# A decoder layer with 32 experts: other sizes of the weight buffers, another order of the weight transfers, and a gather over whole chunks

**Trace summary.** How to read it: one execution, slowest core, us unless ns; L and a number is a source line. 1 busy time by engine, 2 the same in 40 slices (tenths; PEclk the granted TensorE clock), 3 DMA queues, 4 the chain that set the end, 5 groups by cost and what they waited for, 6 DMA issues and landing times.

```text
span 1467.8 us, 21257 instructions
## 1 busy us (share of the span) xinstructions
PE 1291.9 (88%) x6911; PEld 584.0 (40%) x6912; DVE 500.2 (34%) x1080; ACT 234.1 (16%) x527; POOL 40.4 (3%) x69
## 2 busy tenths in 40 slices
PE   4997999997897898777998998777989999999997
PEld 2664666664535233122433333122432443332342
DVE  2245877875325313211323123111221312211323
ACT  1122333331500011100111000000000110100101
POOL 2002000000200000000000000000000000000000
PEclk9999999998997999989999999889989999999999
DMA  8105111210350699999999999999999999999946
GB/s 296 41 19 177 32 34 40 57 33 15 126 222 8 232 409 421 420 420 419 416 403 419 419 419 418 421 421 418 419 419 413 420 416 420 419 421 420 400 193 235
DMA packets 100604, 431.80 MB, mean 294 GB/s; under 512 B 21178, under 2 KB 29685, under 8 KB 67796
## 3 DMA queue, kind: packets, MB, share of 16 engines
q1 hardware_dynamic: 99166, 429.36, 72.7%
q0 software_dynamic: 784, 1.46, 0.4%
q10 hardware_dynamic: 622, 0.59, 0.1%
HBM read 429.51 MB, written 2.23 MB: 294 GB/s over the span
## 4 chain that ended last, share of the span: by engine, by line
PE 55%; DMA 23%; SPq 10%; DVE 4%; issue 3%; ACT 2%; DVEq 2%; ACTq 1%
PE bank L510 51%; DMA arena<-in_w_gate_up_dram 22%; SPq L336 9%; PE bank L513 4%; DVE arena L1309 1%; ACT arena L1072 1%; SPq L362 1%; DMA arena<-in_w_in_dram 1%; DVEq L1589 1%; DMA arena<-in_conv_w_dram 1%; DVE arena L1312 0%; DVE m L1517 0%; DVE s L1559 0%; DVE arena L1552 0%; DVEq L1516 0%
## 5 line engine op out<-in xcount | busy, mean ns | idle before, releaser
L510 PE MATMUL bank<-arena 128*64 128x512 f32 (+12 forms) x6008 | 1179.0, 543 | 118.4 <-DMA arena<-in_w_gate_up_dram 67.1
L510 PEld LDWEIGHTS bank<-arena 128*64 128x64 f32 (+5 forms) x6008 | 486.5, 149 | 771.4 <-issue 546.3
L1312 DVE TENSOR_SCALAR arena<-bank 128x512 f32<-128x512 f32 (+3 forms) x94 | 63.0, 671 | 686.1 <-PE bank L510 676.5
L1072 ACT ACTIVATE arena<-bank 128x384 f32<-128x384 f32 (+3 forms) x246 | 114.7, 487 | 416.2 <-PE bank L513 212.3
L513 PE MATMUL bank<-cst,arena 128*128 128x128 f32 (+5 forms) x593 | 96.3, 291 | 38.8 <-DMA arena<-in_conv_w_dram 12.7
L1278 ACT ACTIVATE arena<-arena 128x512 f32<-128x512 f32 x36 | 22.7, 629 | 546.9 <-DVE arena L1312 546.9
L513 PEld LDWEIGHTS bank<-cst,arena 128*128 128x128 f32 (+5 forms) x593 | 68.3, 146 | 85.7 <-issue 54.4
L1309 DVE TENSOR_TENSOR arena<-arena,bank 128x512 f32<-128x512 f32 (+2 forms) x116 | 72.4, 677 | 20.8 <-PE bank L510 20.3
L1559 DVE TENSOR_REDUCE s<-arena 128x8 f32<-128x512 f32 x64 | 43.9, 686 | 44.9 <-ACT arena L1203 40.8
L1552 DVE SCALAR_TENSOR_TENSOR arena<-arena,cw 128x256 f32<-128x256 f32 x128 | 58.0, 493 | 1.8 <-issue 1.4
L1203 ACT ACTIVATE arena<-bank 128x512 f32<-128x512 f32 x64 | 38.2, 597 | 90.3 <-PE bank L510 90.3
(11 more groups left out here) (178 smaller groups left out, 288.4 us busy)
## 6 DMA issues: line engine op xcount, KB each, us to landing
arena<-in_w_gate_up_dram SPq DMA_DIRECT2D x64, 2048.0 KB, 20.4
arena<-in_w_gate_up_dram SPq DMA_DIRECT2D x128, 1024.0 KB, 22.8
arena<-in_w_down_dram SPq DMA_DIRECT2D x128, 1024.0 KB, 21.8
arena<-in_cache_kv_latent_dram SPq DMA_DIRECT2D x64, 128.0 KB, 2.0
arena<-in_w_in_dram SPq DMA_DIRECT2D x2, 2048.0 KB, 18.4
arena<-in_w_out_dram SPq DMA_DIRECT2D x1, 4096.0 KB, 13.5
arena<-in_w_in_dram SPq DMA_DIRECT2D x2, 1344.0 KB, 10.2
arena<-in_w_uq_dram SPq DMA_DIRECT2D x1, 1152.0 KB, 7.1
```

Source lines behind the costliest of these rows:

```text
L510: return pe.matmul(out, lhsT, rhs, start=a, stop=b)
L1072: return act.activation(out, in_, ACT.Copy)
L1312: return dve.tensor_scalar(out, a, s1, s2, op0, op1) if s2 is not None else dve.tensor_scalar(out, a, s1, None, op0)
```

**Old kernel.**

| what | value |
|---|---|
| time, median of 3 runs | 1472.07 us (1469.53 to 1473.15) |
| the profiled execution, its own time | 1469.61 us |
| its span | 1467.8 us |
| TensorE matmul busy | 1291.9 us, 88% |
| HBM read | 429.51 MB |
| gate_up and down weights | 64 transfers of 2048 KB and 256 of 1024 KB, all issued at line 336 |
| chain that ended last | PE 55%, DMA 23%, SyncE's queue 10% |
| mean granted TensorE clock | 0.956 |

**Computes.**

```python
logits = (xt @ w_router).astype(jnp.float32) + b_router      # xt: 320 x 1024
top_logit, top_expert = lax.top_k(logits, TOP_K)             # 4 of 32
gates = jax.nn.softmax(top_logit, axis=-1)
...
def expert_block(args):
    xb, e = args
    gu = xb @ w_gate_up[e] + b_gate_up[e]                    # w_gate_up[e]: 1024 x 2048, 8 MB
    gate = jnp.minimum(gu[:, :D_EXPERT], SWIGLU_LIMIT)
    up = jnp.clip(gu[:, D_EXPERT:], -SWIGLU_LIMIT, SWIGLU_LIMIT)
    h = (up + 1.0) * gate * jax.nn.sigmoid(SWIGLU_ALPHA * gate)
    return h @ w_down[e] + b_down[e]                         # w_down[e]: 1024 x 1024, 4 MB
...
return jnp.einsum('tkd,tk->td', y_assign.reshape(n_tok, TOP_K, D_MODEL), gates.astype(xt.dtype))
```

**Modification.** It does three things. The place for odd experts grows from two to three 2 MB parts (rows 0 to 5), which start 6 MB before the end of an arena of the same kind; an expert's parts are now three of 2 MB, two of 1 MB for rows 6 and 7, and four of 1 MB for down. The tables that routing needs late (bdn, GT, posT and others) move out of that place, so that expert 1's first three parts are issued once the router's logits are done (route_mm, root), ahead of the token table; after the table, expert 2's first three parts are issued (as item 0 uses up its rows), and then the rest of expert 1. In the gather the third chunk of tokens is a 128-row matmul with a zeroed lower half, where it was 64 rows, and the transposes of the second item's h stand inside the gather, ahead of its last quarter.

```diff
-PARTS = [R_GU, R_GU + 8192, R_DN, ARENA_W - 8192]
+R_ODD = R_W + 10432
+ARENA_W = R_ODD + 6 * 2048
...
+            def weights(e, part):
+
+                if part < 3:
+                    at, arrived = R_GU + 4096 * part, f"gu_in{part}"
+                    if e[1]:
+                        at, arrived = R_ODD + 4096 * part, f"gu_odd{part}"
+                    size, k, src = 4096, 2, w_gate_up[0, bass.ds(e[0], 1), 256 * part:256 * part + 256]
+                elif part < 5:
+                    row = 128 * (part + 3)
+                    at, arrived = R_GU + 2048 * (part + 3), f"gu_in{part}"
+                    size, k, src = 2048, 1, w_gate_up[0, bass.ds(e[0], 1), row:row + 128]
+                else:
+                    u = part - 5
+                    at, arrived = R_DN + 2048 * u, f"dn_in{u}"
+                    size, k, src = 2048, 2, w_down[0, bass.ds(e[0], 1), 256 * u:256 * u + 256]
...
-            for g in range(3):
-                for u in range(4 if g else 2):
-                    weights((0, 0), g, u)
+            for part in range(9):
+                weights((0, 0), part)
+
+            sp.wait_ge(S("route_mm"), 1)
+            sp.wait_ge(S("root"), 7)
+            for part in range(3):
+                weights((1, 1), part)
...
+            def parts012(e):
 
                 begin = first_item(e[0] - 1, 1)
-                for u in range(2):
-                    gu_free(begin, 2 * u + 1)
-                    weights(e, 0, u)
-
-            def expert(e, other, ahead):
+                for part in range(3):
+                    gu_free(begin, 2 * part + 1)
+                    weights(e, part)
+
+            def parts3_8(e):
+                begin = first_item(e[0], 1)
+                for part in (3, 4):
+                    gu_free(begin, part + 3)
+                    weights(e, part)
+                for u in range(4):
+                    dn_free(begin, u)
+                    weights(e, 5 + u)
+
+            def expert(e, other, own_ahead=True):
...
                 begin, before_ = first_item(e[0], 1), first_item(e[0] - 1)
-                if ahead:
+                if own_ahead:
                     before2 = first_item(e[0] - 2)
                     with sp.If(before_ < before2 + 2):
-                        part0(e)
+                        parts012(e)
                 if other is not None:
                     with sp.If(begin > before_ + 1):
-                        part0(other)
-                for u in range(4):
-                    gu_free(begin, 4 + u)
-                    weights(e, 1, u)
-                for u in range(4):
-                    dn_free(begin, u)
-                    weights(e, 2, u)
+                        parts012(other)
+                parts3_8(e)
             sp.wait_ge(S("table"), 1)
-            sp.wait_ge(S("ybias"), 6)
-            weights((1, 1), 0, 0)
-            weights((1, 1), 0, 1)
-            expert((1, 1), (2, 0), False)
-            with sp.Fori(1, NE // 2 - 1) as i:
-                expert((2 * i, 0), (2 * i + 1, 1), True)
-                expert((2 * i + 1, 1), (2 * i + 2, 0), True)
-            expert((NE - 2, 0), (NE - 1, 1), True)
-            expert((NE - 1, 1), None, True)
+            parts012((2, 0))
+            parts3_8((1, 1))
+            expert((2, 0), (3, 1), False)
+            expert((3, 1), (4, 0))
+            with sp.Fori(2, NE // 2 - 1) as i:
+                expert((2 * i, 0), (2 * i + 1, 1))
+                expert((2 * i + 1, 1), (2 * i + 2, 0))
+            expert((NE - 2, 0), (NE - 1, 1))
+            expert((NE - 1, 1), None)
...
-            pool.wait_ge(S("attn_rows"), 1)
-            pool.memset(bdn, 0.0)
+            pool.wait_ge(S("merged"), 6)
             pool.memset(lgT[:], 0.0)
             pool.memset(zero_rows, 0.0)
             pool.memset(GT[:], 0.0).then_inc(S("moe_zero"), 1)
-            pool.wait_ge(S("moe_zero"), 1)
+            pool.memset(bdn, 0.0).then_inc(S("moe_zero"), 1)
+            pool.wait_ge(S("moe_zero"), 2)
             pool.dma_start(bdn[0:NE, :], b_down[0]).then_inc(S("bdn_in"), 16)
-            pool.wait_ge(S("merged"), 6)
+            pool.memset(xn2[NS:128, 2, :], 0.0)
...
+            def h_T_rows(n):
+
+                pe.wait_ge(S("h"), n + 1)
+                for c in range(4):
+                    last = tr(PS[4][:, 128 * c:128 * c + 128], hsb[:, 128 * c:128 * c + 128])
+                last.then_inc(S("h_tr"), 1)
+
+            def gather(v, n=None):
 
                 pe.wait_ge(S("sel"), v)
-                for j in range(4):
-                    for k in (j, j + 4):
-                        for c in range(2):
-                            mm(PS[5 + k // 4][:, 128 * j:128 * j + 128],
-                               xn2[:, c, 128 * k:128 * k + 128], sel[:, c, :], c == 0, False)
-                    for k in (j, j + 4):
-                        p = NS * (k // 4)
-                        last = mm(PS[5 + k // 4][:, 128 * j:128 * j + 128],
-                                  xn2[p:p + NS, 2, 128 * k:128 * k + 128], sel[p:p + NS, 2, :], False, True)
+                for k in range(KD):
+                    if k == 6 and n is not None:
+                        pe.wait_ge(S("selT"), v)
+                        h_T_rows(n)
+                    for c in range(NC):
+                        last = mm(PS[5 + k // 4][:, 128 * (k % 4):128 * (k % 4) + 128],
+                                  xn2[:, c, 128 * k:128 * k + 128], sel[:, c, :], c == 0, c == NC - 1)
                 last.then_inc(S("gathered"), 1)
...
                 with pe.If(i < n_iter - 1):
-                    gather(i + 2)
-                pe.wait_ge(S("selT"), i + 2)
+                    gather(i + 2, 2 * i + 1)
+                with pe.If(i > n_iter - 2):
+                    pe.wait_ge(S("selT"), i + 2)
+                    h_T_rows(2 * i + 1)
                 down(i, 1, e1, few1)
```

More of the change, by code:

```diff
@@ L70 @@
 R_M = R_W + 13568
-ARENA_W = R_M + 8544
-PARTS = [R_GU, R_GU + 8192, R_DN, ARENA_W - 8192]
+R_ODD = R_W + 10432
+ARENA_W = R_ODD + 6 * 2048
 def decoder_layer(nc, ins, consts, outs):
@@ L99, in own @@
             return ctx.enter_context(nc.sbuf_tensor(name, shape, dt))
-        parts = PARTS
-        dn_w = view(parts[2], KD, D)
+        dn_w = view(R_DN, KD, D)
         X = view(R_X, NC, D)
@@ L177, in decoder_layer @@
         bias = view(take(DE), DE)
+        R_G = take(0)
         gsb = [view(take(512), 512) for _ in range(5)]
@@ L180, in decoder_layer @@
         mine = view(take(2 * SLOTS), 2, SLOTS)
-        assert o <= R_M
+        assert o <= R_ODD
         o = R_M
@@ L192, in decoder_layer @@
         scr = view(R_C, NC * DC)
-        bdn = view(R_M + KD * T, D)
         assert take(0) - R_M <= 8544, take(0) - R_M
-        o = R_C + 3 * 512
+        o = R_M + 8544
+        qrT = view(take(512), 512)
+        krn = view(take(NS), NS)
+        rss = view(take(PAGES), PAGES)
+        assert o <= ARENA_W
+        o = R_W + NC * D
         lgT = view(take(384), 384)[0:NE]
+        eq = view(take(NC * TOPK * NE), NC, TOPK * NE).rearrange("p c (k e) -> p c k e", k=TOPK)
+        o = R_G
+        bdn = view(take(D), D)
         GT = view(take(384), 384)
@@ L207, in decoder_layer @@
         lg, M, G = (view(take(NC * NE), NC, NE) for _ in range(3))
-        eq = view(take(NC * TOPK * NE), NC, TOPK * NE).rearrange("p c (k e) -> p c k e", k=TOPK)
-        assert o <= R_M + 8544, o
+        assert o <= R_G + 5 * 512, o
         cst = own("cst", [128, C_W])
@@ L229, in decoder_layer @@
         r8 = own("r8", [128, PAGES, H])
-        rss = own("rss", [128, PAGES])
         m1 = own("m1", [128, 128])
@@ L237, in decoder_layer @@
         pt_sb = own("pt_sb", [1, DEC_B * PAGES], I32)
-        qrT = own("qrT", [128, 512])
-        krn = own("krn", [128, NS])
         pm = own("pm", [128, 2, 2])
@@ L320, in _ @@
             sp.dma_start(wout, w_out[0].rearrange("(k p) n -> p k n", p=128)).then_inc(S("wout_in"), 16)
-            def weights(e, g, u):
-                size = 2048 if g else 4096
-                at = parts[3 if g == 0 and e[1] else g] + size * u
-                dst = sb[:, at:at + size]
[L327 to L335, removed]
+            def weights(e, part):
[12 more added lines that the diff above has]
+                    size, k, src = 2048, 2, w_down[0, bass.ds(e[0], 1), 256 * u:256 * u + 256]
+                dst = sb[:, at:at + size]
                 sp.dma_start(dst.rearrange("p (k n) -> p k n", k=k), src.rearrange("a (k p) n -> p k (a n)", p=128)).then_inc(S(arrived), 16)
@@ L362, in first_item @@
                 return sp.value_load(tab[0:1, bass.ds(e + TAB_ST, 1)], min_val=least, max_val=ITEMS - 1)
-            def part0(e):
+            def parts012(e):
                 begin = first_item(e[0] - 1, 1)
-                for u in range(2):
-                    gu_free(begin, 2 * u + 1)
-                    weights(e, 0, u)
-            def expert(e, other, ahead):
+                for part in range(3):
```

(43 more changed lines are left out.)

**Outcome.** Change in run time: -0.76%.

The changed kernel takes 1460.0 us (median of 4 runs, 1458.15 to 1460.88), the kernel before 1470.8 us beside it. The ratio is 0.9924 with a 95% interval of 0.9905 to 0.9944: 0.8% faster, clear of noise. The profiled execution took 1458.15 us.

What follows compares the result with a forecast made beforehand. The prediction took the weight stream to bound the kernel from 520 us on. Its sum was 1472.1 - 9.5 (stream lead) - 1 (larger buffers) = 1461.5 us, with the gather net within 1 us; range 1455 to 1467 us.

Steps and rivals of the forecast that it cites:

- a lead of 4.0 MB or 9.5 us: Weight stream by 534.6 us: 33.6 MB in against 29.6 before, a lead of 9.5 us kept to the last wait.
- 1 us for larger places: Experts with two items: two megabytes more of buffer may save another microsecond.
- the idle stretch of routing: Routing, 440 to 477 us, DMA at 8 GB/s: expert 1's first 6.3 MB go there, gaining 15 us at most.
- The moments at which items 0 and 1 free their places: Early stream: it stands until item 1 has used rows 6 and 7 (525.9 us), then until its down (534.6 us).
- net within 1 us: TensorE's tail: two gathers' 128-row matmuls may add about 1 us, transposes inside hide one short eviction; net within 1 us.
- The prediction's way to be slower: Stream: fixed issue order, larger parts leave 1 us holes at half of 32 experts, 16 us lost, 1478 us; slower 0.03.

**Why the prediction was right, and where it was not.**

The forecast was 1461.5 us within 1455 to 1467 (its own terms add up to 1461.6); measured were 1460.0. The frame was right: the weight stream bounds the kernel from 520 us on, the bytes in by 535 us decide, and full places cap what an early start can give. It forecast a lead of 4.0 MB or 9.5 us; the gate_up with the last DMA wait ended 10.1 us earlier, counted from the start of the first gather.

That the number came so near is in part luck. The terms of the forecast, 9.5 us for the stream and 1 us for larger places, describe the change without its gather, and the changed kernel with the old gather gained only 3.5 us (1466.65 against 1470.2). The gather, which was put at nothing, brought the other 6.6 us. The bytes show the same offsets. With the old gather the lead 66 us behind the start of the first gather (535 us) was 4.0 MB, just as forecast (21.5 against 17.4); the new gather made it 5.2 MB (22.6), and the larger part at the last wait took some of that back, as told below.

**The main cause is the order of the transfers behind expert 1's first parts.** Before, the next parts in line waited for item 0 to use up its rows while 4.2 MB for expert 2 could have gone, and the stream stood (2 GB/s from 495 to 500 us, 284 GB/s on average from 482 to 520, where a full stream reads 419). The kernel before with only this order took 1464.25 us against 1470.2; the changed kernel with the old order took 1467.3 us against 1460.0. As the stream is full for the 800 us that follow, the bytes gained are still there at the end: with the new order alone the lead was 3.5 MB 66 us behind the start of the first gather and 3.6 MB 871 us behind it; for the whole change it was 5.2 and 5.0 MB. SyncE's queue does not go round a wait: everything behind a waiting part was issued after it in all the traces. The Trainium skill says in "DMA: Bandwidth & Descriptors", section "Anatomy of one DMA — SWDGE (gpsimd) path", that DMA engines do not wait on semaphores, the issuing sequencer does; the traces agree.

**The second cause is the gather.** The changed kernel with the old gather took 1466.65 us, so beside the new order it is worth 6.6 us. The rows show 2.1 us at the first gather, and 1.3 us for each of the two pairs behind the last DMA wait (5.7 us from the start of the gather to down, 7.0 before). The first gather, with the first bias matmuls behind it, was this row of the chain of the kernel before:

```profile
468.95 12.77 PE bank L510 x56
```

In the changed kernel it took 10.65 us. Most of that is the clock: the granted clock read 0.50 for the first 6 us of the old gather and for only about the first 3 us of the new one, in the three traces of the one and the five of the other. Between the changed kernels with old and new gather the last DMA wait differs by 3.7 us, 1.6 us more than the first gather gives. Item 1's down freed its places sooner (530.5 us, with the old gather 534.0 us), and by 535 us the new gather had 1.1 MB more in, 2.7 us of the stream; which of its savings did that was not tried by itself. By the medians the gather alone gains 4.0 us, the order alone 5.9, both together 12.8. The intervals of the three are too wide to show that the two help each other, but the traces do: at the last DMA wait the gather is worth 2.2 us on the old order and 3.4 and 3.7 us on the new one, where the stream waits for places and no longer for the order.

The steps that failed:

- The prediction put the gain into the idle stretch of routing: 6.3 MB, 15 us, less what full places give back. All of it is given back. The changed kernel with that issue put off until after routing took 1458.7 us, and counted from the first gather it had 22.5 MB in for 22.6. The new order was counted within that sum, never as a cause of its own.
- The moments at which items 0 and 1 free their places were taken from the kernel before: 525.9 us for rows 6 and 7, 534.6 us for down. They came at 522.4 and 530.5 us. That is the 1.1 MB by which the lead came out larger than forecast.
- The gather was put at "net within 1 us", with 64 to 128 rows as a cost of up to 1 us. As a whole the gather did not become dearer: each became 0.5 us shorter and hid another 0.8 us of the transposes and their wait, the first one ran in full on the critical path ahead of item 0, and together they came to 6.6 us. The first gather was on a row of the chain of the kernel before and had no term in the sum.
- The larger places were to save a microsecond. In the traces they cost some. Order and gather without larger places and early issue took 1458.1 us and were 11.7 us ahead at the last DMA wait, the whole change 10.1; order alone 8.3 and 6.4 with the rest; gather alone 2.2 and 0.6 with the rest. Each time these two parts of the change cost 1.6 to 1.9 us there. As the early issue by itself changed that point by 0.1 us, it is the larger places. The times agree in sign (1458.1 for 1460.0, 1464.25 for 1466.65, 1466.9 for 1467.3), but none of the differences is clear of the noise.

Where these 1.6 to 1.9 us come from can be read from the traces. With 2 MB parts for rows 0 to 3 alone, the last DMA wait is for a 1 MB part, and 1.9 us of gate_up stand behind it; with the third 2 MB part it is for that one, and 7.1 us stand behind it, 5.2 us more. In return the wait ends 1.4 to 1.8 MB earlier in the stream (359.7 to 360.0 MB moved since 440 us, 361.4 to 361.6 with smaller places), which is only 3.4 to 4.3 us. The part that decides is coarser, and that costs 0.8 to 1.7 us. The rest, 1.0 us at most, is the stream. A kernel with larger places and a small last part was not tried.

The prediction's way to be slower, that larger parts in a fixed order tear holes into the stream, did not happen: from 560 us on the DMA share is 1.01 to 1.02 in all windows of 50 us read from the changed kernel up to 1400 us.

The last 20 us took back about 1.2 us: in the changed kernel the granted clock is 0.61 from 1440 to 1446 us, after 6 us in which TensorE was busy for 1.9, and the last down takes 5.9 us, where it took 4.7 us. The same down took 4.8 to 6.2 us in the other kernels, so it is no matter of one part of the change.

**What to carry to other kernels.**

When one queue issues all loads in program order, look for the wait that stands in front of a transfer whose place is already free; moving that transfer ahead costs nothing and was the larger part of the gain here. Filling an idle stretch of the DMA with an early load was worth nothing here, as the same queue soon stood for want of free places: count the bytes in at the moment when the stream becomes steady, with and without it, before making room for it. And once the stream waits for places, time taken off the compute that frees them shows up in full, so the first item's preparation deserves a look even where the DMA bounds everything later. Look also at the size of the part that the last wait is for: here the matmuls of a part started only when all of it had landed.

**What was not expected of the hardware.**

From 850 to 1050 us the stream is 0.5% slower in the kernels with three 2 MB parts for each expert than in those with two, in all traces. Two windows of the kernel before:

```profile
700.00:750.00 50.00, 48.46 (x275) 18.35 (x272) 11.42 (x24) 4.58 (x10) 0.00 (x0) 1.00 1.00 405
850.00:1050.00 200.00, 164.76 (x952) 59.22 (x952) 45.45 (x95) 19.26 (x39) 0.00 (x0) 0.92 1.02 420
```

and the same of the changed kernel:

```profile
700.00:750.00 50.00, 47.45 (x297) 18.54 (x299) 12.97 (x26) 6.62 (x13) 0.00 (x0) 1.00 1.02 419
850.00:1050.00 200.00, 160.58 (x917) 55.78 (x914) 41.06 (x81) 18.11 (x36) 0.00 (x0) 0.92 1.02 418
```

From 850 to 1050 us the traces have 83.94 to 84.05 MB in the four kernels with two 2 MB parts for each expert, and 83.53 to 83.59 MB in the four with three. Elsewhere the larger places earn some of it back: from 700 to 750 us, where the kernel before falls to 405 GB/s, the changed one keeps 419. From 535 to 1340 us as a whole the kernels with larger places move 0.3 to 0.9 MB less than those with the same order and gather and smaller places (335.69 for 336.55 MB, 336.14 for 336.49, 336.35 for 336.85), 0.1 to 0.3% or 0.8 to 2.1 us. Little of that reaches the last DMA wait, as the same kernels had 0.2 to 0.6 MB more in at the start of the stretch: 871 us behind the start of the first gather they are between 0.1 MB ahead and 0.4 MB behind. Why the larger parts move more slowly (the size of a transfer, where they lie, or their mix) stays open.

The first gather is the other surprise: after the same idle time its granted clock left 0.50 some 3 us earlier when its matmuls were all of 128 rows and went bank by bank, in five traces against three.
